# Turning the S5 input matrices on VectorE in 32x32 squares instead of on TensorE

### What is the reference?

```python
mag = jnp.exp(ar * dt)
lr, li = mag * jnp.cos(ai * dt), mag * jnp.sin(ai * dt)
...
bbr = sr[..., None] * br - si[..., None] * bi
bbi = sr[..., None] * bi + si[..., None] * br
xr = jnp.einsum('bsgc,gnc->bsgn', uf, bbr)
xi = jnp.einsum('bsgc,gnc->bsgn', uf, bbi)
...
_, _, hr, hi = lax.associative_scan(_cmul_combine, (lam_r, lam_i, xr, xi), axis=1)
y = (jnp.einsum('bsgn,gcn->bsgc', hr, c_re) - jnp.einsum('bsgn,gcn->bsgc', hi, c_im) + d * uf)
```

### Which lines change?

The two TensorE transposes and ScalarE's copy out of PSUM are gone. VectorE turns `X` into `w_in_t` by 16 instructions, each on two 32x32 squares (real and imaginary part), between the matrices and the angles. TensorE's wait for `X` and `Z` stands one step of three matmuls earlier; the `bb` by `Z` matmuls stay after the same three steps.

```diff
@@ tensor, body @@
                 project(b, r, 0)
-                project(b, r, 1, range(0, 3))
+                project(b, r, 1, range(0, 2))
                 if not first:
                     pe.wait_ge(gelu_done, p)
                 pe.wait_ge(xz_done, p + 1)
-                for q in range(2):
-                    pe.transpose(px[:, q * P:(q + 1) * P], X[:, q].rearrange("p j c -> p (j c)"), c["ident"][:])
+                project(b, r, 1, range(2, 3))
                 for q in range(2):
                     rows = slice(q * NS, (q + 1) * NS)
@@ scalar, body @@
                     act.wait_ge(ang_done, p + 1)
                     act.activation(trig[:], trig[:], ACT.Sin, scale=TWO_PI).then_inc(trig_done, 1)
-                    act.wait_ge(mats_done, p + 1)
-                    act.activation(w_in_t[:].rearrange("p k n -> p (k n)"), px[:, 0:2 * P], ACT.Copy).then_inc(turned_done, 1)
@@ vector, pair @@
+                def turn_inputs():
+
+                    rows = X[:].rearrange("p k j c -> p k (j c)")
+                    for i in range(P // SQ):
+                        for j in range(P // SQ):
+                            ins = dve.transpose(w_in_t[j * SQ:(j + 1) * SQ, :, i * SQ:(i + 1) * SQ],
+                                                rows[i * SQ:(i + 1) * SQ, :, j * SQ:(j + 1) * SQ])
+                    ins.then_inc(turned_done, 1)
@@ vector, body @@
                     matrices()
+                    turn_inputs()
                     angles()
```

More of the change, by code:

```diff
@@ L28 @@
 CH = 64
+SQ = 32
 NCH = TT // CH
@@ L989, in part_s5 @@
         ysb = m.sb("ysb", [P, 2, 2, NCK])
-        ps, py, px, pin = banks[0:NT], banks[4:6], banks[6], banks[7]
+        ps, py, pin = banks[0:NT], banks[4:6], banks[7]
         raw_in, w_hi_done, w_lo_done, proj_done = w.raw_in, w.hi_done, w.lo_done, m.sem("proj")
@@ L1339, in states @@
                     dve.sem_inc(hp_done, 1)
-                return matrices, angles, taps, states
+                return matrices, turn_inputs, angles, taps, states
             def gated(b, t):
@@ L1347, in body @@
                 if p is not None:
-                    matrices, angles, taps, states = pair(p, r, is_at(p, 0))
+                    matrices, turn_inputs, angles, taps, states = pair(p, r, is_at(p, 0))
                     matrices()
+                    turn_inputs()
                     angles()
```

### What did one profiled run look like?

How to read it: one execution, slowest core, us unless ns; L and a number is a source line. 1 busy time by engine, 2 the same in 40 slices (tenths; PEclk the granted TensorE clock), 3 DMA queues, 4 the chain that set the end, 5 groups by cost and what they waited for, 6 DMA issues and landing times.

```text
span 2217.6 us, 29213 instructions
## 1 busy us (share of the span) xinstructions
PE 2198.4 (99%) x10616; PEld 1797.8 (81%) x10616; DVE 1242.2 (56%) x2315; ACT 937.8 (42%) x1373; POOL 147.7 (7%) x268
## 2 busy tenths in 40 slices
PE   9999999999999999999999999999999999999997
PEld 6788888888888888887777777788888888888886
DVE  7700046556556556547656665356567566665756
ACT  6511145545545545443333333244444364454344
POOL 0000000000000000011111111111002100200100
PEclk9999999999999999999999999999999999999999
DMA  6422111111111011022222222366437526634732
GB/s 213 110 72 67 48 62 58 34 43 57 33 43 57 32 44 48 20 91 84 79 79 83 84 84 88 92 200 196 135 115 234 174 94 190 223 118 126 225 114 77
DMA packets 140108, 223.26 MB, mean 101 GB/s; under 512 B 38832, under 2 KB 82608, under 8 KB 140016
## 3 DMA queue, kind: packets, MB, share of 16 engines
q1 hardware_dynamic: 119936, 160.39, 23.5%
q0 software_dynamic: 20080, 61.64, 8.0%
HBM read 166.25 MB, written 54.53 MB: 100 GB/s over the span
## 4 chain that ended last, share of the span: by engine, by line
PE 94%; DVE 3%; DMA 1%; ACT 1%; issue 1%; SPq 0%; DVEq 0%; ACTq 0%
PE c_bank L106 29%; PE c_bank L107 28%; PE c_bank L108 28%; PE c_bank L452 1%; PE c_bank L473 1%; PE c_bank L460 1%; PE c_bank L471 1%; PE c_bank L1144 1%; PE c_bank L1132 1%; PE c_bank L1140 1%; PE c_bank L445 1%; DVE n_sumsq L838 1%; DMA x_xs<-x_in 1%; PE c_bank L1121 0%; PE c_bank L478 0%
## 5 line engine op out<-in xcount | busy, mean ns | idle before, releaser
L106 PE MATMUL c_bank<-u_hi,c_w_both 128*128 128x512 f32 x1216 | 488.0, 401 | 4.2 <-DVE u_lo L821 1.9
L108 PE MATMUL c_bank<-u_hi,c_w_both 128*128 128x512 f32 x1216 | 474.5, 390 | 0.0
L107 PE MATMUL c_bank<-u_lo,c_w_both 128*128 128x512 f32 x1200 | 468.4, 390 | 0.0
L106 PEld LDWEIGHTS c_bank<-u_hi,c_w_both 128*128 128x128 f32 x1216 | 228.3, 188 | 73.6 <-issue 20.6
L108 PEld LDWEIGHTS c_bank<-u_hi,c_w_both 128*128 128x128 f32 x1216 | 228.3, 188 | 49.2
L107 PEld LDWEIGHTS c_bank<-u_lo,c_w_both 128*128 128x128 f32 x1200 | 225.6, 188 | 43.3 <-issue 0.2
L1737 ACT ACTIVATE c_w_both<-c_raw 128x1024 fp32r<-128x1024 f32 x90 | 95.5, 1061 | 176.0 <-PE c_bank L108 161.7
L1191 ACT ACTIVATE s_stage<-c_bank 128x512 f32<-128x512 f32 x80 | 47.7, 596 | 207.4 <-PE c_bank L108 172.4
L108 PE MATMUL c_bank<-t_oa_hi,c_w_both 128*128 128x512 f32 (+1 forms) x344 | 132.2, 384 | 0.0
L107 PE MATMUL c_bank<-t_oa_lo,c_w_both 128*128 128x512 f32 (+1 forms) x344 | 132.2, 384 | 0.0
L106 PE MATMUL c_bank<-t_oa_hi,c_w_both 128*128 128x512 f32 (+1 forms) x344 | 132.2, 384 | 0.0
(11 more groups left out here) (334 smaller groups left out, 4529.0 us busy)
## 6 DMA issues: line engine op xcount, KB each, us to landing
c_raw<-w_in_in SPq DMA_DIRECT2D x44, 512.0 KB, 4.0
gates_scratch<-s_stage POOLq DMA_DIRECT2D x64, 256.0 KB, 2.7
t_ein<-gates_scratch SPq DMA_DIRECT2D x64, 256.0 KB, 4.6
c_raw<-w_o_hg_in SPq DMA_DIRECT2D x32, 512.0 KB, 4.0
c_raw<-w_out_in SPq DMA_DIRECT2D x32, 512.0 KB, 3.6
c_raw<-w_ple_gate_in SPq DMA_DIRECT2D x32, 512.0 KB, 3.5
iv_rows_scratch<-n_iv_stage SPq DMA_DIRECT2D x32, 256.0 KB, 2.3
hg_ivn<-iv_rows_scratch SPq DMA_DIRECT2D x32, 256.0 KB, 2.8
```

The lines of the kernel that those rows point to most:

```text
L106: pe.matmul(out, w_hi, u_hi, start=first, stop=False)
L107: pe.matmul(out, w_hi, u_lo, start=False, stop=False)
L108: return pe.matmul(out, w_lo, u_hi, start=False, stop=last)
```

### How long did it take before?

| what | us |
|---|---|
| median of 3 runs | 2219.55 (2219.49 to 2220.21) |
| the profiled execution's own time | 2219.21 |
| its span in the profile | 2217.6 |
| TensorE matmuls, busy | 2198.4 (99%) |
| VectorE, busy | 1242.2 (56%) |
| ScalarE, busy | 937.8 (42%) |
| PE's share of the chain that ended last | 94% |

### What was expected?

TensorE was taken to bound each of 16 pairs; a 2.5 us turn would make it wait 0.75 us for the states, 0.45 net of the saving, about 7 us in all: 2226 us, between 2215 and 2238.

### Did it help?

Run time went up by 2.5%.

| what | before | after |
|---|---|---|
| median, us | 2219.52 (4 runs) | 2273.51 (4 runs, 2272.48 to 2275.24) |
| ratio to before | | 1.0246, 95% interval 1.0234 to 1.0258 |
| the profiled execution's own time, us | 2219.21 | 2272.48 |
| its span in the profile, us | 2217.6 | 2270.9 |
| mean granted TensorE clock, share of full speed | 0.998 | 0.990 |

The kernel became 54.0 us slower, 3.4 us in each of 16 pairs; 6.5 us were forecast in all. First the page after, its busy times and its chain that ended last. TensorE's share of the chain was 94% before; the new links are the squares (L1299) and the issue and flight of the small loads of `w_intra` (L1048).

A forecast was written before the change was run, and what follows sets the result against it.

The forecast's parts named there:

- the size of the turn: VectorE's 16 instructions ahead of the angles in each pair: 2.1 to 3.0 us, say 2.5.
- the path that TensorE waits for: Late in each pair TensorE waits for the states: slack 1.8 us, 1.5 once TensorE is earlier; wait 0.65 us.
- the direction: Whole kernel: slower by over 0.2%, chance 0.56.
- the way from the angles to the split: Delayed angles hold back ScalarE's sine and weight rounding, then VectorE's split, taps and states: about 2.15 us.
- dropped copy: ScalarE no longer makes a copy, which takes 0.36 us off the delay of the angles.
- the saving: Two transposes leave TensorE in each pair: 0.3 us, 16 times, 5 us or 0.22%.
- TensorE's wake-up: Added to TensorE's wait for the states in each pair, raising it from 0.65 to 0.75 us.
- its allowances: Per pair: 0.36 us for ScalarE's copy, TensorE 0.3 us earlier, and the wake-up; net loss 0.45 us.

### Why the kernel became slower, and why the prediction was wrong

Two steps of the forecast failed: the size of the turn, and the path that TensorE waits for. A third term, the clock, was not in it.

**The main cause.** The 16 squares take 3.98 us of VectorE in each pair and stand ahead of the angles. VectorE starts a pair only when TensorE has ended the one before, and from there one thread runs through all engines: matrices, squares, angles, ScalarE's sine, its sigmoid and weight rounding, VectorE's weight split, the taps (VectorE's copies of the product of `bb` and `Z` out of PSUM), SyncE's eight small loads that build the matrix `w_intra` from them, and the output matmuls that end the pair. That thread had about 0.95 us of slack on the mean of the pairs, so most of the 3.98 us ended as TensorE's wait at the output matmuls: the trace after shows 36.7 us of such waits, 2.3 us a pair, of which 29.3 us are put down to the loads and 7.4 us to the states, where before there was one wait of 1.1 us in the whole stage. Most of the rest of the 54.0 us is the clock's, below. With the same squares moved behind the angles, into the 3.55 us that VectorE waits for the rounding anyway, the kernel took 2223.5 us in place of 2273.5.

**Right: the direction, and the way from the angles to the split.** The forecast said that a delay of the angles passes through sine and rounding to the split, less ScalarE's dropped copy. The trace shows this chain, with VectorE's wait for the rounding still 3.55 us (3.82 before); the dropped copy thus gave 0.27 us of the 0.36 that were reckoned.

**Nearly right: the saving.** The forecast gave 5 us for the transposes that leave TensorE; without any turn the kernel took 4.2 us less than before (0.9982, interval 0.9973 to 0.9992). The 0.1 us that the sum allows for TensorE's wake-up had no row; in the trace after TensorE starts 0.20 us behind the end of the states where they come last, and 0.04 us behind the landing of the last load.

**Mis-sized: the turn.** It was put at 2.5 us, from the distances of neighbours with 112 and 16 elements, and took 3.98 us. Those neighbours read PSUM and write 16 partitions, always the same ones; plain copies of just these blocks, from SBUF and each to other partitions than the one before, took 3.18 us in the same place, and turning adds 0.05 us to each. Single squares followed one another in 0.136 us to the same partitions and in 0.173 us to others; which of the differences makes the neighbours cheaper no run took apart. The Trainium skill, "VectorE: DVE Perf Modes", section "The TRN2 errata", gives an SBUF-to-SBUF instruction of VectorE 58 cycles and one for each element (fewer in its faster modes) at 0.96 GHz, which by estimate is at most 0.127 us for 64 elements. The copies here follow one another at 0.20 us and the squares at 0.25 us, so the measurement decides, against that row. The section itself says that the row is too low for single instructions and that a fixed part of about 150 cycles was measured, which by estimate gives 0.22 us. With 4.0 us in place of 2.5, the forecast's own sum gives 2.1 us of wait a pair, 1.9 net with its allowances, 31 us: 2251 us.

**Missed: the path that ends last.** The forecast took the states for what TensorE waits for, with 1.8 us of slack (1.5 once TensorE is earlier). Behind the same split stand the taps, and behind them eight small loads of `w_intra` that SyncE issues one by one over 5.2 to 5.7 us; the last landed 1.7 to 3.6 us after its issue. This could be read from the trace before (SyncE's issues in the pair at 1125 us, then size and flight of the last load):

```profile
1140.40 5.35 SPq L1047 DMA_DIRECT2D s_w_intra<-s_msb  x8
...
s_w_intra<-s_msb SPq DMA_DIRECT2D x1, 2.0 KB, 3.3
```

The last load goes out at about 1145.2 us and lands at 1148.5, and TensorE asks for it at 1149.10: a slack of 0.6 us, where the states had 1.8. In 14 of the 16 pairs it was 0.2 to 1.0 us. The runs agree: half of the squares, 1.98 us a pair, should have cost next to nothing by the states' slack; the kernel took 2231.9 us, 16.4 us more than without any turn, 1.0 us a pair (eleven pairs waited 0.5 to 1.4 us, five not at all). So the real slack was near 0.95 us on the mean, against the 1.9 us that the states have on the same count (1.5 plus the 0.36 us of the dropped copy). That is 0.9 us a pair, 14 us in all. Moving only the taps ahead of the split, with the squares left where they were, took the loads out of TensorE's waits and gave back 29.6 us; by estimate some 10 us of these are the loads' own, and the rest comes in about equal parts from states that end 0.64 us earlier and from the clock.

**Missed: a wait costs more than its length.** From half of the squares to all of them VectorE's turn grew by 16 x 2.0 = 32 us, but the kernel by 41.6 us. In the trace after, the twelve matmuls behind a wait of 2.45 us took 2.2 us; behind one of 3.18 us they took 4.1 us at a granted clock that had fallen to 1.2 GHz, and they stand in the thread that the next pair waits for. The mean granted clock was 0.996 with half of the squares, 0.990 with all, and 0.985 with 32 single squares (2295.5 us). Some 10 us are an estimate from this difference, and the traces bear it out: over the 16 pairs these twelve matmuls, up to the next matmul, took 32.3 us without any turn, 33.7 with half of the squares and 44.7 with all. No run took the clock alone away.

Together: 2226 forecast, 24 for the size of the turn, 14 for the path and about 10 for the clock make 2274; 2273.5 were measured. The last two terms are themselves taken from measured times, so the sum sorts the loss and does not prove its parts.

### What carries over to other kernels?

When work is put into a thread that closes on itself once per pass, list everything that hangs on the delayed result, down to small DMAs issued one by one, and take the smallest slack, not that of the heaviest consumer. Many small VectorE instructions are priced from the same operation at the same shape, or with a wide margin, since neighbours with another source and other partitions gave 0.13 to 0.19 us for what took 0.25. If the added work feeds only a later step, as `w_in_t` here, look first for a wait of that engine to put it in: the same 4 us cost 50 us less behind the angles.

### What did the runs show of the hardware?

- A VectorE transpose of two 32x32 fp32 squares took 0.25 us from start to start, of one 0.136 us before a neighbour that writes the same 32 partitions and 0.173 us before one that writes others, and a copy of the same 32x64 block 0.20 us. The Trainium skill, "Vector Engine (DVE) Microarchitecture Reference", section 3.8, says the transposing array sustains an element per cycle and lane. The second square's 0.08 us (0.25 less 0.173) for 32 elements is more than twice that, by estimate from 0.96 GHz. No run here tells what the rest is.
- TensorE fell to 1.2 GHz behind a wait of 3.18 us and kept 2.4 GHz behind one of 2.45 us; where it fell, the matmuls on the critical thread went from 2.2 to as much as 4.1 us. The length of the wait alone does not tell which it will be: with plain copies in place of the squares the clock fell behind waits of 2.22 to 2.60 us.
